# Router logits: from token tiles as the stationary operand to router columns in four column groups

## The chip, the cores and the metric

The kernel runs on one core of one Trainium2 chip. The metric is the time of one launch on the device in microseconds; a kernel's time is the median of its runs.

## The reference

One step of a hybrid decoder trunk with two layers over 264 tokens (256 of a prompt, 8 samples), 1024 features. Each layer is a mixer (HGRN2 and pooling) with an output projection, then a feed-forward part: a dense SwiGLU in layer 0, and in layer 1 a mixture that takes the best 2 of 8 experts for every token. What the change touches is the first line of the mixture:

```python
def moe(h, router, wg, wu, wd):
    logits = (h @ router).astype(jnp.float32)      # (tokens, 1024) @ (1024, 8)
    top_v, top_i = lax.top_k(logits, TOP_K)
    gates = jax.nn.softmax(top_v, axis=-1)
    combine = jnp.sum(jax.nn.one_hot(top_i, N_EXPERTS, dtype=jnp.float32) * gates[..., None], axis=-2)
    y = jnp.zeros_like(h)
    for e in range(N_EXPERTS):
        y = y + combine[..., e:e + 1].astype(h.dtype) * swiglu(h, wg[e], wu[e], wd[e])
    return y
```

## The kernel before

Features lie on partitions: x is `xT`, eight tiles (kt = 0 to 7) of 128 features by 264 tokens. Weights come as units of f32, are split by ScalarE into a rounded part `w_hi` and by VectorE into a rest `w_lo`, and TensorE multiplies with three products of each (hi by hi, hi by lo, lo by hi). The order of work on every engine is written out by hand, and engines wait for one another through counting semaphores.

The stage in question is the output projection of layer 1 (`out1`). Its eight units each make one feature tile of x. Units 0 to 3 end in `out_part` (line 1634), units 4 to 7 run in `weight_pass` (lines 1490 to 1492); unit n writes to `bank[n % 4]`. After every unit VectorE adds the result to `xT` (line 1213), and in its next step `scale_m` (line 1204) makes `scaled_m`, that tile times the norm's gains. VectorE also splits the coming units (line 987; the first expert unit at line 1034), and GpSimd and ScalarE update the samples' states at the same time. The function `beside_out` (line 1680) puts more work behind each unit n on TensorE: `route_tile(kt)` and, from n = 5 on, `turn_tokens(n - 5)`.

`route_tile(kt)` (line 1657) waits for scaled tile kt and multiplies it with the router: three matmuls, one for each 88 tokens, with 128x88 of the tokens as the stationary operand and 128x8 of the router moving (line 1664). All eight tiles add up in `bank[7]`, 88 tokens on partitions by 3 x 8 logits. Tiles 0 and 1 come after unit 3, tile 2 after unit 4 and so on, tile 5 after unit 7; tiles 6 and 7 come behind the pass. `turn_tokens(n)` (line 1669) transposes 4 x 128 features of 88 tokens; group 0 waits for four scaled tiles, and groups 3 to 5 stand behind the last routing tile. ScalarE rounds a turned group to `h_hi` (line 645), VectorE makes the rest `h_lo` (`rest_of_tokens`, line 1249).

Then VectorE, in one queue: it waits for `routed`, copies the logits (line 1268), ranks them in four steps (lines 1275 to 1278), makes `chosen` (line 1279), two groups of `rest_of_tokens`, and `slot` (line 1287), for which TensorE has counted the chosen in three matmuls (lines 1735 to 1739) behind the first two of eight sums of squares (`sum_m`, line 1728). TensorE's next count (line 1743) waits for `slot`. From `slot` VectorE marks the places of tokens (line 1294), and TensorE gathers the tokens of each expert (line 1762); VectorE makes the rest of those (`packed`, line 1256). The product of the first expert unit (line 1790) waits for the first such rest. From there to the tail TensorE works through 8 experts.

Of the kernel before, what the change touches and what calls it, by code (L numbers as in the profile page):

```python
# [9 lines left out]
T = SEQ + DEC  # L10
# [31 lines left out]
C_LOWER = C_PICK + 4 * DEC  # L42
C_COLS = C_LOWER + N_EXPERTS * N_EXPERTS

# [29 lines left out]
def build_program(nc, a, o):  # L74
# [9 lines left out]
    with ctx:  # L84
        def sb(name, shape, dt=f32):
            return ctx.enter_context(nc.sbuf_tensor("sb_" + name, shape, dt))
# [28 lines left out]

        router = sb("router", [128, KT, N_EXPERTS])
        logits = sb("logits", [128, 3, N_EXPERTS])
# [84 lines left out]
        turner = at("turner", [128, 3, ROWS + 4 * N_EXPERTS], 120448, f32r)  # L202
        gate_parts = turner[:, :, ROWS:].rearrange("p i (e q) -> p i e q", q=4)
        greater = at("greater", [128, 3, N_EXPERTS, N_EXPERTS], 41728)
        equal = at("equal", [128, 3, N_EXPERTS, N_EXPERTS], 42496)
# [84 lines left out]

        CHOSEN, LONGEST, GAP, HALVED, ROUTED = 6, 9, 18, 26, 27
        H_BANKS = (4, 5, 6, 0, 1, 2)
# [663 lines left out]
        def _(dve):  # L956
# [304 lines left out]
            def step_of(ins, last=True):  # L1261

                ins.then_inc(route, 1)
                steps[0] += 1
                if last:
                    dve.wait_ge(route, steps[0])
            dve.wait_ge(routed, 1)
            step_of(dve.tensor_copy(logits[tok, :, :], bank[7][tok, 0:3 * N_EXPERTS].rearrange("p (i e) -> p i e", i=3)))

# [11 lines left out]
            for n in (1, 2):  # L1281
# [4 lines left out]
            dve.wait_ge(route, CHOSEN)  # L1286
            step_of(dve.scalar_tensor_tensor(slot[tok, :, :].rearrange("p i e -> p (i e)"), bank[7][tok, 32:32 + 3 * N_EXPERTS], 1.0,
                                             chosen[tok, :, :].rearrange("p i e -> p (i e)").bitcast(f32), ALU.add, ALU.mult))
# [10 lines left out]
            dve.wait_ge(counted, 1)  # L1299
            step_of(dve.tensor_reduce(longest[:, :], bank[7][:, 64:64 + N_EXPERTS], AX.X, ALU.max))  # L1300
            step_of(dve.tensor_copy(longest_i[:, :], longest[:, :]), last=False)
# [162 lines left out]
        def _(pe):  # L1464
# [41 lines left out]
            for layer in range(DEPTH):  # L1506
# [150 lines left out]
                def route_tile(kt):  # L1657

                    if kt == 0:
                        pe.wait_ge(tail_copied, L + 1)  # L1660
                        pe.wait_ge(router_in, 16)
                    pe.wait_ge(scaled_done, kt + 1)
                    for i, (t0, rows) in enumerate(TOKEN_TILES):
                        mm = pe.matmul(bank[7][0:rows, N_EXPERTS * i:N_EXPERTS * (i + 1)], scaled_m[:, kt, t0:t0 + rows], router[:, kt, :],
                                       start=(kt == 0 and i == 0), stop=(kt == KT - 1), skip_group_check=True)
                    if kt == KT - 1:
                        mm.then_inc(routed, 1)

                def turn_tokens(n):
# [10 lines left out]
                def beside_out(it, s):  # L1680
# [12 lines left out]
                    n = 4 * it + s  # L1693
                    for kt in {3: (0, 1), 4: (2,), 5: (3,), 6: (4,), 7: (5,)}.get(n, ()):
                        if L:
                            route_tile(kt)
# [27 lines left out]
            def sum_m(kts):  # L1724

                for kt in kts:
# [7 lines left out]
            width = N_EXPERTS * 3  # L1734
            pe.matmul(bank[7][:, 32:32 + width], before_r[0:ROWS, :], chosen[0:ROWS, :, :].rearrange("p i e -> p (i e)"), start=True, stop=False,
                      skip_group_check=True)
            pe.matmul(bank[7][:, 32 + N_EXPERTS:32 + width], ones_r[0:ROWS, :], chosen[0:ROWS, 0, :].unsqueeze(1).broadcast_to([ROWS, 2, N_EXPERTS]),
                      start=False, stop=False, skip_group_check=True)
            pe.matmul(bank[7][:, 32 + 2 * N_EXPERTS:32 + width], ones_r[0:ROWS, :], chosen[0:ROWS, 1, :], start=False, stop=True,
                      skip_group_check=True).then_inc(placed, 1)  # L1740
            for i in range(3):
                pe.wait_ge(route, CHOSEN + 1)
                mm = pe.matmul(bank[7][:, 64:64 + N_EXPERTS], ones_r[0:ROWS, :], chosen[0:ROWS, i, :], start=(i == 0), stop=(i == 2))
            mm.then_inc(counted, 1)
# [163 lines left out]
def constants():  # L1908
# [38 lines left out]
def layouts(inputs):  # L1947
# [14 lines left out]
        "pool_w_cols": v["pool_w"].transpose(0, 2, 1, 3),  # L1962
        "router_cols": v["router"][0].reshape(KT, 128, N_EXPERTS).transpose(1, 0, 2),
        "consts": constants(),
# [27 lines left out]
```

## Time and profile before

| | us |
|---|---|
| median of 3 runs | 862.3 (862.11 to 862.82) |
| profiled execution, device time | 862.83 |
| profiled execution, span from first to last instruction | 860.7 |
| TensorE busy in it | 840.1 |
| VectorE busy | 680.5 |
| ScalarE busy | 569.7 |
| GpSimd busy | 172.9 |

In the rows below PE is TensorE (PEld its weight loads), DVE is VectorE, ACT is ScalarE, POOL is GpSimd; L1664 is line 1664 of the kernel. A timeline row gives start, duration, engine, line, operation, output and inputs, the stationary size as rows*columns, the moving shape, a count of merged records and, in brackets, how long the engine had been idle and who ended that.
### The profile page before, as it was taken

Reading aid. Unit: us, or ns where it says so; the run is one execution under the profiler, and the core shown is the slowest. Engines: PE = TensorE matmul, PEld = TensorE weight load, DVE = VectorE, ACT = ScalarE, POOL = GpSimd, SP = SyncE. Lnnn points to the kernel's source line nnn. Section 1 sums busy time; section 2 is a strip of 40 time slices with the busy share of each in tenths; the row PEclk is TensorE's granted clock in tenths of the full one; section 3 lists DMA queues with packets and bytes.
Section 4 is the critical chain, followed back from the end, with each engine's and each line's share of the span. In section 5 each row is a group of like instructions: output and inputs, shape, how many; then the busy total and the mean of one; then the engine's idle time right before and its main releaser. Section 6 shows DMA issues by size and latency. Waiting matters only on the chain.

```text
span 860.7 us, 14479 instructions
## 1 busy us (share of the span) xinstructions
PE 840.1 (98%) x5535; PEld 736.8 (86%) x5535; DVE 680.5 (79%) x845; ACT 569.7 (66%) x703; POOL 172.9 (20%) x149
## 2 busy tenths in 40 slices
PE   5999999999999999999999999999999999999996
PEld 5999899999999999998988777777777777777776
DVE  5899578777665547886787889898998989898964
ACT  6856666454544347556947878786978787787742
POOL 4432085556411123222700000000000000000001
PEclk9999999999999999999999999999999999999997
DMA  8842168555677536334494999899999999999911
GB/s 300 314 162 81 68 210 279 187 176 186 234 281 273 191 97 220 124 99 172 135 312 154 372 371 414 321 405 357 386 376 358 390 344 415 319 422 321 396 44 51
DMA packets 52404, 222.01 MB, mean 258 GB/s; under 512 B 6208, under 2 KB 6336, under 8 KB 51694
## 3 DMA queue, kind: packets, MB, share of 16 engines
q1 hardware_dynamic: 50670, 209.61, 66.6%
q0 software_dynamic: 960, 9.50, 3.0%
q10 hardware_dynamic: 720, 2.18, 0.6%
q8 instruction: 35, 0.57, 0.3%
q14 instruction: 19, 0.16, 0.1%
HBM read 214.25 MB, written 7.47 MB: 258 GB/s over the span
## 4 chain that ended last, share of the span: by engine, by line
PE 91%; ACT 3%; DVE 3%; issue 1%; POOL 1%; DMA 1%; DVEq 0%; ACTq 0%; POOLq 0%
PE bank L1790 42%; PE bank L1490 12%; PE bank L1491 12%; PE bank L1492 12%; PE bank L1517 2%; PE bank L1846 2%; PE bank L1634 2%; PE bank L1570 1%; PE bank L1762 1%; PE bank L1799 1%; ACT sb_w_hi L570 1%; POOL at_square L428 1%; DVE sb_w_lo L1034 1%; DMA sb_raw<-in_in_units_dram 1%; PE bank L1728 0%
## 5 line engine op out<-in xcount | busy, mean ns | idle before, releaser
L987 DVE TENSOR_TENSOR sb_w_lo<-sb_raw,sb_w_hi 128x1024 fp32r<-128x1024 f32 (+1 forms) x116 | 170.7, 1473 | 63.6 <-ACT sb_w_hi L570 62.3
L1490 PE MATMUL bank<-at_act_hi,sb_w_hi 128*128 128x264 f32 x672 | 193.8, 288 | 8.2 <-DVE sb_w_lo L987 8.2
L570 ACT ACTIVATE sb_w_hi<-sb_raw 128x1024 fp32r<-128x1024 f32 (+1 forms) x116 | 127.1, 1102 | 105.7 <-PE bank L1492 101.8
L1491 PE MATMUL bank<-at_act_lo,sb_w_hi 128*128 128x264 f32 x672 | 191.2, 284 | 0.0
L1492 PE MATMUL bank<-at_act_hi,sb_w_lo 128*128 128x264 f32 x672 | 191.0, 284 | 0.0
L1790 PE MATMUL bank<-sb_w_hi,at_packed 128*96 128x512 f32 (+1 forms) x768 | 189.5, 375 | 0.5 <-issue 0.2
L1034 DVE TENSOR_TENSOR sb_w_lo<-at_raw_e,sb_w_hi 128x1408 fp32r<-128x1408 f32 (+1 forms) x112 | 159.8, 1447 | 26.1 <-ACT sb_w_hi L638 26.0
L638 ACT ACTIVATE sb_w_hi<-at_raw_e 128x1408 fp32r<-128x1408 f32 (+1 forms) x112 | 139.1, 1242 | 38.0 <-PE bank L1790 37.9
L1034 DVE TENSOR_TENSOR sb_w_lo<-sb_raw,sb_w_hi 128x1408 fp32r<-128x1408 f32 (+1 forms) x104 | 149.8, 1479 | 16.5 <-ACT sb_w_hi L638 16.5
L1790 PEld LDWEIGHTS bank<-sb_w_hi,at_packed 128*96 128x96 f32 x768 | 122.3, 161 | 38.6 <-issue 0.6
L638 ACT ACTIVATE sb_w_hi<-sb_raw 128x1408 fp32r<-128x1408 f32 (+1 forms) x104 | 130.1, 1259 | 32.6 <-PE bank L1790 32.1
L1490 PEld LDWEIGHTS bank<-at_act_hi,sb_w_hi 128*128 128x128 f32 x672 | 127.4, 190 | 8.3 <-DVE sb_w_lo L987 8.2
L1491 PEld LDWEIGHTS bank<-at_act_lo,sb_w_hi 128*128 128x128 f32 x672 | 127.5, 190 | 0.1
L1492 PEld LDWEIGHTS bank<-at_act_hi,sb_w_lo 128*128 128x128 f32 x672 | 126.8, 189 | 0.0
L1790 PE MATMUL bank<-sb_w_lo,at_packed 128*96 128x512 f32 (+1 forms) x384 | 102.1, 374 | 0.0
L556 POOL TENSOR_TENSOR at_square_f<-at_square_f 128x264 f32<-128x264 f32 x5 | 3.7, 748 | 415.3 <-ACT at_square_f L935 414.7
L1790 PEld LDWEIGHTS bank<-sb_w_lo,at_packed 128*96 128x96 f32 x384 | 61.9, 161 | 19.9
L1790 PE MATMUL bank<-sb_w_hi,at_hid_hi 128*96 128x512 f32 x176 | 55.1, 395 | 0.6 <-DVE at_hid_lo L1355 0.6
L1790 PE MATMUL bank<-sb_w_hi,at_hid_lo 128*96 128x512 f32 x176 | 54.8, 392 | 0.0
L1790 PE MATMUL bank<-sb_w_lo,at_hid_hi 128*96 128x512 f32 x176 | 54.6, 391 | 0.0
L1492 PE MATMUL bank<-at_ffn_hi,sb_w_lo 128*128 128x264 f32 x176 | 50.1, 284 | 0.0
L1490 PE MATMUL bank<-at_ffn_hi,sb_w_hi 128*128 128x264 f32 x176 | 50.0, 284 | 0.0
(271 smaller groups left out, 1276.6 us busy)
## 6 DMA issues: line engine op xcount, KB each, us to landing
sb_raw<-in_moe_w_up_dram SPq DMA_DIRECT2D x36, 704.0 KB, 7.0
at_raw_e<-in_moe_w_down_dram SPq DMA_DIRECT2D x49, 512.0 KB, 7.0
at_raw_e<-in_moe_w_gate_dram SPq DMA_DIRECT2D x35, 704.0 KB, 8.7
sb_raw<-in_up_units_dram SPq DMA_DIRECT2D x44, 512.0 KB, 3.3
sb_raw<-in_moe_w_gate_dram SPq DMA_DIRECT2D x29, 704.0 KB, 8.5
sb_raw<-in_in_units_dram SPq DMA_DIRECT2D x39, 512.0 KB, 3.9
sb_raw<-in_moe_w_down_dram SPq DMA_DIRECT2D x39, 512.0 KB, 5.2
at_raw_e<-in_moe_w_up_dram SPq DMA_DIRECT2D x28, 704.0 KB, 6.1
```

Source lines behind the costliest of these rows:

```text
L428: gp.tensor_tensor(square[:, to:to + width, :], square[:, to:to + width, :], square[:, of:of + width, :], ALU.add).then_inc(squared, 1)
L570: act.activation(w_hi[s][:, 0:kts, :], raw[s][:, 0:kts, :], ACT.Copy).then_inc(hi_done, 1)
L638: act.activation(w_hi[u % SPLIT_RING][:, 0:kts_cols, :], raw_e[raw_slot(j, turn)][:, 0:kts_cols, :], ACT.Copy).then_inc(moe_hi, 1)
L987: dve.tensor_tensor(w_lo[s][:, 0:kts, :], raw[s][:, 0:kts, :], w_hi[s][:, 0:kts, :].bitcast(f32), ALU.subtract).then_inc(lo_done, 1)
L1034: dve.tensor_tensor(lo, raw_e[raw_slot(j, turn)][:, 0:kts_cols, :], hi.bitcast(f32), ALU.subtract).then_inc(moe_lo, 1)
L1490: pe.matmul(out[:, 0:T], w_hi[s][:, k, :], hi[:, c, :], start=(c == 0), stop=False)
L1491: pe.matmul(out[:, 0:T], w_hi[s][:, k, :], lo[:, c, :], start=False, stop=False)
L1492: mm = pe.matmul(out[:, 0:T], w_lo[s][:, k, :], hi[:, c, :], start=False, stop=(c == halves * kts - 1))
L1517: mm = pe.matmul(bank[score_bank(i)][:, 128 * h:128 * (h + 1)], left(h), right(h), start=True, stop=True)
L1634: mm = pe.matmul(bank[s][:, 0:T], w[s][:, k, :], x[:, k, :], start=(k == HEADS and n == 0), stop=(k == HEADS - 1 and n == 2))
L1790: mm = pe.matmul(bank[first_bank + p][0:CAP, 0:width], s, w[:, c0:c0 + width], start=(k == 0 and n == 0), stop=(k == last and n == 2))
L1846: mm = pe.matmul(bank[kt][:, 0:T], packed[0:CAP, PLACES[e], half, 128 * kt:128 * (kt + 1)], slot_hot[0:CAP, e, :], start=(e == 0 and half ...
```

## The change

The router becomes the stationary operand and the tokens stream. For feature tile kt the stationary operand is 32 columns, `router[:, kt:kt + 4, :]`, of which the first eight are this tile's router columns and the rest those of the next three tiles (the router array gets three more tiles of zeros at its end). It is put into the column group 32 * (kt % 4) of the array, and its 264 results go to the 32 partitions of that group in `bank[7]`; tiles 4 to 7 add to what tiles 0 to 3 left. So every quadrant of partitions holds two of the eight tiles, experts on partitions. `router` tiles 0 to 3 stand after unit 6, 4 and 5 after unit 7, 6 and 7 behind the pass as before.

VectorE copies the 128x264 to `expert_rows`; `logits_by_token` then multiplies it on TensorE, 88 tokens at a time, with a constant that has a one where partition % 32 is the expert. That adds the four quadrants, drops the columns that don't belong, and brings tokens to partitions. It stands after turned group 4. The logits go to columns 288 and on of `bank[7]`, and the later counts move by 288 columns too; VectorE's step numbers grow by one.

```diff
-        router = sb("router", [128, KT, N_EXPERTS])
+        router = sb("router", [128, KT + 3, N_EXPERTS])
...
+        expert_rows = at("expert_rows", [128, T], 43264)
...
             dve.wait_ge(routed, 1)
-            step_of(dve.tensor_copy(logits[tok, :, :], bank[7][tok, 0:3 * N_EXPERTS].rearrange("p (i e) -> p i e", i=3)))
+            step_of(dve.tensor_copy(expert_rows[:, :], bank[7][:, 0:T]), last=False)
+            dve.wait_ge(routed, 2)
+            step_of(dve.tensor_copy(logits[tok, :, :], bank[7][tok, 288:288 + 3 * N_EXPERTS].rearrange("p (i e) -> p i e", i=3)))
...
                     pe.wait_ge(scaled_done, kt + 1)
-                    for i, (t0, rows) in enumerate(TOKEN_TILES):
-                        mm = pe.matmul(bank[7][0:rows, N_EXPERTS * i:N_EXPERTS * (i + 1)], scaled_m[:, kt, t0:t0 + rows], router[:, kt, :],
-                                       start=(kt == 0 and i == 0), stop=(kt == KT - 1), skip_group_check=True)
+                    rows = slice(32 * (kt % 4), 32 * (kt % 4 + 1))
+                    mm = pe.matmul(bank[7][rows, 0:T], router[:, kt:kt + 4, :].rearrange("p k e -> p (k e)"), scaled_m[:, kt, :],
+                                   start=(kt < 4), stop=(kt >= 4), skip_group_check=True, tile_position=(0, rows.start))
                     if kt == KT - 1:
                         mm.then_inc(routed, 1)
+
+                def logits_by_token():
+
+                    pe.wait_ge(route, 1)
+                    for i, (t0, rows) in enumerate(TOKEN_TILES):
+                        mm = pe.matmul(bank[7][0:rows, 288 + N_EXPERTS * i:288 + N_EXPERTS * (i + 1)], expert_rows[:, t0:t0 + rows],
+                                       consts[:, C_EACH:C_COLS], start=True, stop=True)
+                    mm.then_inc(routed, 1)
...
-                    for kt in {3: (0, 1), 4: (2,), 5: (3,), 6: (4,), 7: (5,)}.get(n, ()):
+                    for kt in {6: (0, 1, 2, 3), 7: (4, 5)}.get(n, ()):
                         if L:
                             route_tile(kt)
                     if L and n >= 5:
...
                     for n in range(3, 6):
                         turn_tokens(n)
+                        if n == 4:
+                            logits_by_token()
...
+    c[:, C_EACH:C_COLS] = i[:, None] % 32 == e[None, :]
```

## Rows read from the trace of the kernel before

**Rows 1.** The page: busy time of TensorE, and the chain by engine.
```profile
PE 840.1 (98%) x5535; PEld 736.8 (86%) x5535; DVE 680.5 (79%) x845; ACT 569.7 (66%) x703; POOL 172.9 (20%) x149
...
PE 91%; ACT 3%; DVE 3%; issue 1%; POOL 1%; DMA 1%; DVEq 0%; ACTq 0%; POOLq 0%
```
**Rows 2.** Waits of TensorE, 415 to 860 us: total, times, longest.
```profile
PE bank L1762 <- DVE at_packed L1256: 0.5, 1, 0.5
PE bank L1790 <- issue: 0.2, 1, 0.2
```
**Rows 3.** Timeline of TensorE, 415 to 437 us.
```profile
415.13 0.56 PE L1664 MATMUL bank<-sb_router,at_scaled_m 128*88 128x8 f32 x6
416.59 0.64 PE L1664 MATMUL bank<-sb_router,at_scaled_m 128*88 128x8 f32 x6 [0.90 <-DVE at_scaled_m L1204]
417.08 0.37 PE L1490 MATMUL bank<-at_mix_hi,sb_w_hi 128*128 128x264 f32 x1
...
423.88 0.61 PE L1677 MATMUL bank<-sb_consts,at_scaled_m 128*88 128x128 f32 x4
424.25 0.37 PE L1490 MATMUL bank<-at_mix_hi,sb_w_hi 128*128 128x264 f32 x1
...
427.25 0.56 PE L1664 MATMUL bank<-sb_router,at_scaled_m 128*88 128x8 f32 x6
...
431.02 0.56 PE L1664 MATMUL bank<-sb_router,at_scaled_m 128*88 128x8 f32 x6
431.44 0.61 PE L1677 MATMUL bank<-sb_consts,at_scaled_m 128*88 128x128 f32 x4
431.89 1.03 PE L1664 MATMUL bank<-sb_router,at_scaled_m 128*88 128x8 f32 x12
432.78 1.49 PE L1677 MATMUL bank<-sb_consts,at_scaled_m 128*88 128x128 f32 x12
434.10 1.06 PE L1728 MATMUL bank<-at_square_m,sb_consts 128*128 128x264 f32 x4
435.04 0.25 PE L1735 MATMUL bank<-sb_chosen,sb_before_r 88*128 88x24 f32 x1
...
436.23 0.50 PE L1743 MATMUL bank<-sb_chosen,sb_ones_r 88*128 88x8 f32 x3 [0.72 <-DVE sb_slot L1287]
```
**Rows 4.** Timeline of VectorE, 421 to 442 us.
```profile
421.96 1.14 DVE L1204 TENSOR_SCALAR at_scaled_m<-sb_xT,sb_vecs 128x264 f32<-128x264 f32 x1
...
428.18 2.72 DVE L1034 TENSOR_TENSOR sb_w_lo<-sb_raw,sb_w_hi 128x1408 fp32r<-128x1408 f32 x1
...
431.69 0.36 DVE L1204 TENSOR_SCALAR at_scaled_m<-sb_xT,sb_vecs 128x264 f32<-128x264 f32 x1
...
432.96 0.18 DVE L1268 COPY sb_logits<-bank 88x24 f32<-88x24 f32 x1 [0.32 <-PE bank L1664]
...
434.72 0.17 DVE L1279 TENSOR_SCALAR sb_chosen<-sb_rank 88x24 fp32r<-88x24 f32 x1
434.81 1.28 DVE L1249 TENSOR_TENSOR at_h_lo<-bank,at_h_hi 88x512 fp32r<-88x512 f32 x2
436.01 0.17 DVE L1287 SCALAR_TENSOR_TENSOR sb_slot<-bank,sb_chosen 88x24 f32<-88x24 f32 x1
...
441.21 1.02 DVE L1256 TENSOR_TENSOR at_packed<-bank,at_packed 128x384 fp32r<-128x384 f32 x2
```
**Rows 5.** A stretch: length, busy PE, PEld, DVE, ACT, POOL (records), PEclk, DMA, GB/s.
```profile
415.00:424.00 9.00, 8.10 (x76) 8.01 (x75) 8.96 (x10) 9.00 (x26) 9.00 (x6) 1.00 0.61 190
```
**Rows 6.** TensorE at the tail; stretches with length, busy time (records), PEclk, DMA, GB/s.
```profile
845.75 4.56 PE L1846 MATMUL bank<-at_slot_hot,at_packed 96*128 96x264 f32 x36
851.04 2.16 PE L1899 MATMUL bank<-sb_consts,at_square_f 128*88 128x1 f32 x18 [0.72 <-DVE sb_xT L1419]
...
851.60:851.80 0.20, 0.20 (x5) 0.83 0.00 0
851.80:852.00 0.20, 0.20 (x3) 0.50 0.00 0
```

More of the change, by code:

```diff
@@ L42 @@
 C_LOWER = C_PICK + 4 * DEC
-C_COLS = C_LOWER + N_EXPERTS * N_EXPERTS
+C_EACH = C_LOWER + N_EXPERTS * N_EXPERTS
+C_COLS = C_EACH + N_EXPERTS
 V_MIX, V_FFN, V_FINAL, V_LB, V_HG, V_POOL = 0, 16, 32, 40, 48, 56
@@ L289, in build_program @@
         PIECES = ((0, 512), (512, 512), (1024, 384))
-        CHOSEN, LONGEST, GAP, HALVED, ROUTED = 6, 9, 18, 26, 27
+        CHOSEN, LONGEST, GAP, HALVED, ROUTED = 7, 10, 19, 27, 28
         H_BANKS = (4, 5, 6, 0, 1, 2)
@@ L1286, in _ @@
             dve.wait_ge(route, CHOSEN)
-            step_of(dve.scalar_tensor_tensor(slot[tok, :, :].rearrange("p i e -> p (i e)"), bank[7][tok, 32:32 + 3 * N_EXPERTS], 1.0,
+            step_of(dve.scalar_tensor_tensor(slot[tok, :, :].rearrange("p i e -> p (i e)"), bank[7][tok, 320:320 + 3 * N_EXPERTS], 1.0,
                                              chosen[tok, :, :].rearrange("p i e -> p (i e)").bitcast(f32), ALU.add, ALU.mult))
@@ L1299, in _ @@
             dve.wait_ge(counted, 1)
-            step_of(dve.tensor_reduce(longest[:, :], bank[7][:, 64:64 + N_EXPERTS], AX.X, ALU.max))
+            step_of(dve.tensor_reduce(longest[:, :], bank[7][:, 352:352 + N_EXPERTS], AX.X, ALU.max))
             step_of(dve.tensor_copy(longest_i[:, :], longest[:, :]), last=False)
@@ L1734, in _ @@
             width = N_EXPERTS * 3
-            pe.matmul(bank[7][:, 32:32 + width], before_r[0:ROWS, :], chosen[0:ROWS, :, :].rearrange("p i e -> p (i e)"), start=True, stop=False,
+            pe.matmul(bank[7][:, 320:320 + width], before_r[0:ROWS, :], chosen[0:ROWS, :, :].rearrange("p i e -> p (i e)"), start=True, stop=False,
                       skip_group_check=True)
-            pe.matmul(bank[7][:, 32 + N_EXPERTS:32 + width], ones_r[0:ROWS, :], chosen[0:ROWS, 0, :].unsqueeze(1).broadcast_to([ROWS, 2, N_EXPERTS]),
+            pe.matmul(bank[7][:, 320 + N_EXPERTS:320 + width], ones_r[0:ROWS, :], chosen[0:ROWS, 0, :].unsqueeze(1).broadcast_to([ROWS, 2, N_EXPERTS]),
                       start=False, stop=False, skip_group_check=True)
-            pe.matmul(bank[7][:, 32 + 2 * N_EXPERTS:32 + width], ones_r[0:ROWS, :], chosen[0:ROWS, 1, :], start=False, stop=True,
+            pe.matmul(bank[7][:, 320 + 2 * N_EXPERTS:320 + width], ones_r[0:ROWS, :], chosen[0:ROWS, 1, :], start=False, stop=True,
                       skip_group_check=True).then_inc(placed, 1)
@@ L1742, in _ @@
                 pe.wait_ge(route, CHOSEN + 1)
-                mm = pe.matmul(bank[7][:, 64:64 + N_EXPERTS], ones_r[0:ROWS, :], chosen[0:ROWS, i, :], start=(i == 0), stop=(i == 2))
+                mm = pe.matmul(bank[7][:, 352:352 + N_EXPERTS], ones_r[0:ROWS, :], chosen[0:ROWS, i, :], start=(i == 0), stop=(i == 2))
             mm.then_inc(counted, 1)
@@ L1962, in layouts @@
         "pool_w_cols": v["pool_w"].transpose(0, 2, 1, 3),
-        "router_cols": v["router"][0].reshape(KT, 128, N_EXPERTS).transpose(1, 0, 2),
+        "router_cols": np.pad(v["router"][0].reshape(KT, 128, N_EXPERTS).transpose(1, 0, 2), ((0, 0), (0, 3), (0, 0))),
         "consts": constants(),
```

## The prediction

> **What bounds the kernel now.** I read the page first: TensorE is busy for 98% of the span and the chain that ended last runs through it for 91% [rows 1]. Then the waits of TensorE from 415 us to the end: between the routing and the tail there are a few tenths here and there, the longest waits on packed tokens 0.5 us [rows 2]. So from the moment the expert loop has begun, TensorE is dense, and whatever shifts its start shifts the end by the same amount. The change lies in the stage before it, the output projection of layer 1 and the routing, 415 to 442 us, and there I read the timelines of TensorE and VectorE side by side.
>
> What is to be seen there. A projection unit (24 records) takes 3.00 us, 424.25 to 427.25; the routing of one feature tile (three matmuls, six records) takes 0.42, 431.02 to 431.44; turning four tiles of tokens takes 0.45, 431.44 to 431.89, and 0.44 in a row of three, 432.78 to 434.10 [rows 3]. TensorE waits twice: 0.90 us for the second scaled tile at 416.59, and 0.72 us for the slot numbers at 436.23 [rows 3]. The second is the one that matters. VectorE reads the logits at 432.96, 0.04 after the last routing matmul ends at 432.92. It then ranks them in steps that wait for one another, starts the choice at 434.72, computes two token remainders (1.28 us) and makes the slot numbers at 436.01 [rows 4]. TensorE waits for these, and from there VectorE goes on without a hole to the first packed remainder at 441.21 [rows 4], for which the first expert product waits 0.2 us [rows 2]. So the end of the kernel hangs on the moment at which logits by token can be read: 432.92 now. The sum below is the shift of that moment.
>
> **Part 1: routing leaves units 3 to 5.** Unit 3 ends at 415.13 and unit 4 starts at 417.08 [rows 3]; between lie two routing tiles and the 0.90 us wait. Both go, and unit 4 starts 1.95 us earlier. The routing tile after unit 4 goes as well, so unit 5 would end at 415.13 + 2 x 3.00 = 421.1 us. But the next thing in TensorE's queue is the first turning of tokens, which asks for four scaled tiles, and VectorE starts the fourth at 421.96 and takes 1.14 us, until 423.10 [rows 4]. VectorE is busy for 8.96 of the 9 us from 415 to 424 [rows 5] and waits for TensorE nowhere in them, so this time stays. The turning moves from 423.88 only to 423.15, and the 2.0 us won become a hole. With the 0.45 us of turning and 3.00 of unit 6, unit 6 ends at 426.60 instead of 427.25: 0.65 won.
>
> **Part 2: four streams after unit 6.** From the end of unit 6 to the end of unit 7 it was 431.02 - 427.25 = 3.77 us, with one routing tile of 0.42 in it [rows 3], so 3.35 without. The new burst (call it X4) stands in its place: unit 7 ends at 426.60 + X4 + 3.35 = 429.95 + X4. The trace shows no matmul in a column group. The nearest row is the sum of squares: an f32 product of 264 columns with a full stationary tile is two records, four of them start at 434.10 and the next work at 435.04 [rows 3], 0.235 us a record with one change of shape included. Ends of the price: no overlap between groups, eight records, X4 = 1.88; four complete streams at once, two records deep, X4 = 0.47. I take the middle, as a supposition: in the rows each record follows the one before it in program order, and a product's second record uses the same columns as its first, so it comes after that. Then only the second record of one group and the first of the next run together, five slots instead of eight: X4 = 1.18, and for a pair three slots instead of four, X2 = 0.70. Unit 7 ends at 431.13 (now 431.02).
>
> The Trainium skill, "TensorE: Matmul & The Clock Gate", Part 3, says that matmuls start and end strictly in program order; by that the five slots follow, but no run here shows it yet. The Trainium skill, "TensorEngine Tiling (Array Packing)", Key Properties, also says that changing the tiling mode drains the engine, which speaks against the change; no run here shows that yet.
>
> A change between column groups and the full array is not in the trace; the nearest row is a routing tile that starts on an empty engine, 0.49 us (416.59 to 417.08) against 0.42 [rows 3]. So emptying and refilling costs some 0.07, and seven such changes (in and out of three bursts, one around the closing products) at most 0.5 us. The 0.235 of a record has one change in it already, so I put nothing more into the sum and keep the 0.5 for the upper end of the range.
>
> **Part 3: the last two pairs.** After unit 7 come the pair of tiles 4 and 5 (X2), a turning (0.45) and the pair 6 and 7 (X2). Tile 7 needs the last scaled tile, which VectorE ends at 431.69 + 0.36 = 432.05 [rows 4], 1.03 after unit 7. VectorE's long split before it (2.72 us from 428.18 [rows 4]) starts with unit 6's end some 0.65 earlier and so ends before unit 7 does; it isn't late. The streams end at 431.13 + 0.70 + 0.45 + 0.70 = 432.98. Before, the routing ended at 432.92: nothing is won here.
>
> **Part 4: what is added behind.** VectorE copies 128x264 out of PSUM, at most 0.4 us (its scaling of the same shape takes 0.36 [rows 4]); meanwhile TensorE turns two more groups, 2 x 0.44 = 0.88, so the copy is covered. If the cover were gone the copy would be seen with its 0.4. Only then come the three closing products, in TensorE's queue behind those two turnings: loads of 88 columns, a few moving ones, six records, the same shape as a routing tile, 0.42. So logits by token are there 0.88 + 0.42 = 1.30 us after the streams end, where they were there at once. Queued behind the new wait of VectorE are the ranking and the two token remainders; the remainders could fill it but stand after the choice, so VectorE idles. TensorE's cover behind the closing product, one turning (0.44) and the sums (0.94), is shorter than the 1.93 us from the logits to the end of the choice (434.72 + 0.17 [rows 4]), so it waits there, but this wait is part of the same chain and not an addition.
>
> **Sum.** 432.98 + 1.30 = 434.28 against 432.92: +1.36 us. The larger constants and router arrays are loaded at the start, in transfers that are needed only 400 us later; nothing. The profiled execution took 862.83 us with its span of 860.7; it lies 0.5 above the median of 862.3. The shift is the same in either, so the forecast is 862.3 + 1.36 = 863.7.
>
> **Rivals.**
> No overlap at all: the groups don't run side by side and the change doesn't do what it says. X4 = 1.88 and X2 = 0.94: unit 7 ends at 431.83, the streams at 431.83 + 0.94 + 0.45 + 0.94 = 434.16, the logits at 435.46, +2.54: 864.8, slower. It decides as soon as f32 records of different groups exclude each other. For it: every record in this trace follows the next at the full price of its columns. Against it: nothing that the trace shows.
>
> Complete overlap: X4 = X2 = 0.47. Unit 7 ends at 430.42; tile 7 waits for its scaled tile until 431.50, the streams end at 431.97, the logits come at 433.27, +0.35: 862.7. The Trainium skill's tiling page ("TensorEngine Tiling (Array Packing)", Key Properties) states that tiles run their loads and matmuls in parallel; no row here shows it, and its rule alone would give this case.
>
> The clock: TensorE now gets a hole of 2.0 us before 423.15, and a thin stretch around the choice. At the end of the trace dense work stops at 845.75 + 4.56 = 850.31, some one-column products follow from 851.04, and the granted clock goes from 1.00 to 0.50 (1.2 GHz) near 851.7 [rows 6]. Against it: the stretch from 415.13 to 417.08 is as thin [rows 3], and 415 to 424 us stays at 1.00 [rows 5]. If the clock falls in the new hole, unit 6 takes 6.00 instead of 3.00: +3.0 on top, 866.7.
>
> The hole doesn't come: if VectorE had the fourth scaled tile before 421.1, the 2.0 us would be kept and, with complete overlap, 860.7 would be reached. VectorE's unbroken row of work speaks against it.
>
> **How the numbers follow.** Five slots 0.38, no overlap 0.29, complete overlap 0.18, the clock 0.10, the hole absent 0.05. A measurement of this kernel tells about 0.2% from no change, 1.7 us: the bounds are 860.6 and 864.0. Five slots lie inside unless the mode changes add 0.35 us (0.30 inside, 0.08 slower), complete overlap inside (0.18), no overlap almost always outside (0.25 slower, 0.04 inside), the clock slower (0.10), the absent hole 0.04 faster and 0.01 inside. Together faster 0.04, same 0.53, slower 0.43. The range from 862.4 to 865.3 takes in the two ends of X and up to 0.5 for mode changes, and leaves out the clock, the absent hole and a rest of the complete overlap.
>
> **What the profile after would show.** Right: a hole of some 2.0 us before the first turning, with a scaled tile as releaser; unit 7 ending near 431.1; stream records in a burst of about 1.2 us for four; closing products 0.9 after the last stream; VectorE waiting for them before the logits; everything later moved by about 1.4 us. The stream records' start distances tell the three prices apart: 0.235 each, or pairs together, or all four groups together. Wrong, if the first turning isn't held by the scaled tile, if the shift at the slot numbers isn't the shift at the end, or if the granted clock leaves 1.00 before the tail.

## The result and the profile after

The changed kernel takes 866.1 us (median of 6 runs, 863.4 to 867.4) against 862.2: a ratio of 1.0043, 95% interval [1.0033, 1.0054]. It is slower by 3.9 us, beyond the upper end of the forecast. Its six runs differ by more than the change that was forecast: one took 863.4 at a mean granted clock of 0.997, the other five 865.4 to 867.4 at 0.991 to 0.995. The profiled execution took 866.7 us (0.991) with a span of 864.6, where before had 860.7; the rows below are from it. Lines have moved: the token turning is L1689, the streams L1668, the closing product L1677, the counts around the choice L1749 and L1757, the first expert product L1804.

The timeline of TensorE from 422 to 446 us, which answers to [rows 3]:

```profile
422.89 0.95 PE L1689 MATMUL bank<-sb_consts,at_scaled_m 128*88 128x128 f32 x4 [2.15 <-DVE at_scaled_m L1206]
423.50 0.57 PE L1494 MATMUL bank<-at_mix_hi,sb_w_hi 128*128 128x264 f32 x1
...
427.89 0.66 PE L1668 MATMUL bank<-at_scaled_m,sb_router 128*32 128x264 f32 x8
428.48 0.64 PE L1689 MATMUL bank<-sb_consts,at_scaled_m 128*88 128x128 f32 x4
...
431.95 0.64 PE L1668 MATMUL bank<-at_scaled_m,sb_router 128*32 128x264 f32 x4
432.52 0.64 PE L1689 MATMUL bank<-sb_consts,at_scaled_m 128*88 128x128 f32 x4
433.09 0.64 PE L1668 MATMUL bank<-at_scaled_m,sb_router 128*32 128x264 f32 x4
433.66 1.07 PE L1689 MATMUL bank<-sb_consts,at_scaled_m 128*88 128x128 f32 x8
434.57 0.56 PE L1677 MATMUL bank<-sb_consts,at_expert_rows 128*88 128x8 f32 x6
...
437.25 0.25 PE L1749 MATMUL bank<-sb_chosen,sb_before_r 88*128 88x24 f32 x1 [0.76 <-DVE sb_chosen L1283]
...
438.44 0.50 PE L1757 MATMUL bank<-sb_chosen,sb_ones_r 88*128 88x8 f32 x3 [0.72 <-DVE sb_slot L1291]
...
445.06 0.98 PE L1804 MATMUL bank<-sb_w_hi,at_packed 128*96 128x512 f32 x3
```

VectorE's two copies; the second answers to the logits row of [rows 4]:

```profile
433.77 0.43 DVE L1270 COPY at_expert_rows<-bank 128x264 f32<-128x264 f32 x1 [0.30 <-PE bank L1668]
435.17 0.18 DVE L1272 COPY sb_logits<-bank 88x24 f32<-88x24 f32 x1 [0.96 <-PE bank L1677]
```

The hole that was forecast is there: TensorE stands still for 2.15 us, until the fourth scaled tile. But then unit 6 runs from 423.50 to 427.89, 4.4 us instead of 3.0. The stretches of TensorE (length, busy time with records, PEclk, DMA share, GB/s) show why:

```profile
422.00:423.00 1.00, 0.11 (x1) 1.00 0.35 84
423.00:424.00 1.00, 1.00 (x6) 0.51 0.93 349
425.00:426.00 1.00, 1.00 (x6) 0.50 0.01 6
426.00:427.00 1.00, 1.00 (x9) 0.79 0.00 0
427.00:428.00 1.00, 1.00 (x13) 1.00 0.00 0
...
440.00:441.00 1.00, 1.00 (x5) 0.54 0.96 406
442.00:443.00 1.00, 1.00 (x5) 0.50 0.00 0
443.00:444.00 1.00, 1.00 (x6) 0.75 0.00 0
```

The granted clock fell to 0.50 (1.2 GHz) as the hole ended and stood there until 426.4; a second time it fell near 440, after the thin stretch around the choice (waits of 0.76 and 0.72 us with small matmuls between), and came back near 443.5.

Where the 3.9 us of the two profiled spans lie, by the same step in both traces:

| step | before | after | difference |
|---|---|---|---|
| VectorE's head scaling ahead of the projection (L1193, after L1195) | 405.29 | 404.91 | -0.38 |
| end of unit 6 | 427.25 | 427.89 | +0.64 |
| logits by token are read | 432.96 | 435.17 | +2.21 |
| count behind the slot numbers | 436.23 | 438.44 | +2.21 |
| first expert product | 441.87 | 445.06 | +3.19 |
| first sum of the tail (L1419, after L1423) | 845.24 | 849.52 | +4.28 |
| span | 860.7 | 864.6 | +3.9 |

Four things are in it that the sum of the forecast didn't have: something before the projection is shorter, the clock takes its share twice, the experts, whose code is the same, take 1.1 us more (404.46 from the first expert product to the first sum of the tail, against 403.37), and the tail is 0.4 us shorter (15.08 from its first sum to the end, against 15.46). The experiments part these.

### The profile page after: what moved, and what is told of

It reads as the page before. It is cut to its first block, busy times and chain, and to the rows that moved or that the text cites. A ratio compares the mean times of both kernels' runs of the same rounds, so it can differ in the third digit from the quotient of the medians.

```text
span 864.6 us, 14428 instructions
## 1 busy us (share of the span) xinstructions
PE 842.7 (97%) x5509; PEld 737.1 (85%) x5509; DVE 680.0 (79%) x846; ACT 569.9 (66%) x703; POOL 172.9 (20%) x149
## 4 chain that ended last, share of the span: by engine, by line
PE 91%; DVE 4%; ACT 3%; issue 1%; DMA 1%; DVEq 0%; ACTq 0%
PE bank L1804 41%; PE bank L1494 12%; PE bank L1495 12%; PE bank L1496 12%; PE bank L1521 2%; PE bank L1860 2%; PE bank L1638 2%; PE bank L1776 1%; PE bank L1574 1%; DVE sb_w_lo L989 1%; PE bank L1813 1%; DVE sb_w_lo L1036 1%; DMA sb_raw<-in_in_units_dram 1%; ACT sb_w_hi L572 0%; PE bank L1630 0%
## 5 line engine op out<-in xcount | busy, mean ns | idle before, releaser
L1804 PE MATMUL bank<-sb_w_hi,at_packed 128*96 128x512 f32 (+1 forms) x768 | 190.4, 377 | 0.2 <-DVE at_packed L1258 0.2
L1804 PEld LDWEIGHTS bank<-sb_w_hi,at_packed 128*96 128x96 f32 x768 | 122.6, 161 | 39.3 <-DVE at_packed L1258 0.6
L1804 PE MATMUL bank<-sb_w_lo,at_packed 128*96 128x512 f32 (+1 forms) x384 | 102.2, 375 | 0.0
L1804 PEld LDWEIGHTS bank<-sb_w_lo,at_packed 128*96 128x96 f32 x384 | 61.9, 161 | 19.3
L1804 PE MATMUL bank<-sb_w_hi,at_hid_hi 128*96 128x512 f32 x176 | 55.0, 393 | 0.6 <-DVE at_hid_lo L1359 0.6
L1804 PE MATMUL bank<-sb_w_lo,at_hid_hi 128*96 128x512 f32 x176 | 54.9, 393 | 0.0
L1804 PE MATMUL bank<-sb_w_hi,at_hid_lo 128*96 128x512 f32 x176 | 54.9, 393 | 0.0
```

What stands on the lines that cost most here:

```text
L1804: mm = pe.matmul(bank[first_bank + p][0:CAP, 0:width], s, w[:, c0:c0 + width], start=(k == 0 and n == 0), stop=(k == last and n == 2))
```

## The experiments

The clock theory: TensorE's hole and the thin stretch let the clock fall, and each fall costs. Its rival, the path theory: the longer way to the logits (copy, turnings, closing product) makes all of it, and the slow clock is covered.

**Filling the hole.** Sixteen products whose results nobody reads go ahead of the first turning.

```diff
+                def fill(count, b):
+                    for _ in range(count):
+                        pe.matmul(bank[b][:, 0:T], mix_hi[:, 0, 0:128], mix_hi[:, 0, :], start=True, stop=True)
...
+                    if L and n == 5:
+                        fill(16, 5)
                     if L and n >= 5:
                         turn_tokens(n - 5)
```

> The changed kernel, with 16 products of 128x264 (results unused, into a bank that is free then) put on TensorE ahead of the first turning of tokens, where the changed kernel's TensorE stood still for 2.15 us; they cost 16 x 0.12 = 1.9 us that nothing waits for. Clock theory: the granted clock fell to 0.50 twice in the profiled run (423.0 to 426.4 and 440.1 to 443.5 us), each fall cost some 1.5 us, and the first comes from this hole. Then the first fall goes, unit 6 takes 3.0 us again, and the median falls from 866.1 to about 864.6; the second fall stays in part of the runs. Path theory: the 3.9 us come from the longer way to the logits (copy, two turnings, closing products) alone, and the slow clock costs only TensorE time that VectorE covers. Then it stays at 866.

Measured: 865.1 us; one run of five at 863.15, the other four from 865.1 to 865.4. The run at 863.15 was profiled. TensorE does more work and is done earlier:

```profile
422.89 0.61 PE L1689 MATMUL bank<-sb_consts,at_scaled_m 128*88 128x128 f32 x4 [0.21 <-DVE at_scaled_m L1206]
...
426.33 0.66 PE L1668 MATMUL bank<-at_scaled_m,sb_router 128*32 128x264 f32 x8
...
436.88 0.50 PE L1764 MATMUL bank<-sb_chosen,sb_ones_r 88*128 88x8 f32 x3 [0.72 <-DVE sb_slot L1291]
...
442.51 0.84 PE L1811 MATMUL bank<-sb_w_hi,at_packed 128*96 128x512 f32 x3 [0.27 <-issue]
```

and on VectorE, where the logits are read:

```profile
433.61 0.18 DVE L1272 COPY sb_logits<-bank 88x24 f32<-88x24 f32 x1 [0.97 <-PE bank L1677]
```

The turning starts at 422.89 as in the changed kernel, and unit 6 ends 1.56 us earlier (426.33 against 427.89). That is the price of the first fall. From the count to the first expert product it is 5.63 us, as before (441.87 - 436.23 = 5.64), where the changed kernel has 6.62: the second fall, absent in this execution, costs 0.98. This fill doesn't touch the stretch around the choice, so that the second fall is absent here isn't its work: of the six profiled executions with that stretch and no fill in it, two show the fall (the changed kernel and one below).

**Filling both.** As above, and 6 and 5 such products ahead of the two waits around the choice.

```diff
             sum_m(range(2))
+            fill(6, 4)
             pe.wait_ge(plain_rounded, 2)
             pe.wait_ge(route, CHOSEN)
...
+            fill(5, 4)
             for i in range(3):
                 pe.wait_ge(route, CHOSEN + 1)
```

> As with the first hole filled, and also 6 and 5 such products ahead of the two waits around the choice and the slot numbers, where TensorE stood still for 0.76 and 0.72 us. Clock theory: no fall before the tail, about 862.8 (the way to the logits, +0.4 to +0.9, is all that is left), and the spread of the runs (863.4 to 867.4) shrinks to under 1 us. Path theory: 866 as before, since the way is the same.

Measured: 863.65 us (863.0 to 865.0, 11 runs), ratio to before 1.0020 [1.0011, 1.0029]. Work that is of no use takes 2.4 us off the changed kernel. The path theory falls as an account of all of it. The spread of 2.0 us stayed larger than expected; no trace shows what the four runs above 864 did. The profiled one was at 863.0 with the clock at 1.00 up to the tail.

**Half of the fill.** With the choice's stretch filled, 8 products instead of 16 ahead of the turning.

> The changed kernel with the stretch around the choice filled, and the first hole filled by 8 products instead of 16, so that TensorE stands still for 1.1 us instead of 0.2. Clock theory: it depends on how long TensorE is idle, so falls get rarer than with the whole hole; a time between 863.6 (both filled) and 865.2 (one fall in each run), by runs with and without a fall. If any stop of TensorE ahead of the turning is enough, one fall in each run, 865.2.

Measured: 863.8 us (863.1 to 865.7, 11 runs), no different from the whole fill. In the profiled run TensorE stood still for 1.19 us and the clock stayed:

```profile
422.85 0.61 PE L1689 MATMUL bank<-sb_consts,at_scaled_m 128*88 128x128 f32 x4 [1.19 <-DVE at_scaled_m L1206]
```

```profile
423.00:424.00 1.00, 1.00 (x10) 1.00 0.85 310
424.00:425.00 1.00, 1.00 (x11) 1.00 0.72 299
```

So it isn't any stop that costs; 2.15 us did, and 1.19 didn't in this execution. How it went in the other ten runs no trace shows. In all the profiled executions the fall goes with the long hole: the four with one of 2.15 to 2.17 us (the changed kernel, and below the places alone, one column group and the old addresses) have the fall behind it, the ten others don't.

**The places alone.** The kernel before with its own products at the new places.

```diff
-                    for kt in {3: (0, 1), 4: (2,), 5: (3,), 6: (4,), 7: (5,)}.get(n, ()):
+                    for kt in {6: (0, 1, 2, 3), 7: (4, 5)}.get(n, ()):
```

> The kernel before, with its own three products for each tile, but the tiles at the new places: 0 to 3 after unit 6, 4 and 5 after unit 7. No streams, no closing product. Clock theory: the hole ahead of the first turning is there (about 2 us) and the clock falls behind it in most runs. The way: unit 6 ends 0.65 earlier, four tiles at 0.42 instead of one, so unit 7 ends at 431.6, the logits come at 433.8 instead of 432.9, +0.8; with a fall +2.3: 863.1 without and 864.5 with a fall, most runs near the second. Path theory: 863.1 in all runs.

Measured: 864.2 us, ratio 1.0021 [1.0012, 1.0030]; four of eleven runs from 862.65 to 862.76 (mean granted clock 0.997), seven from 863.8 to 865.4 (0.993 to 0.995). In the profiled run, of the second kind, the hole and the fall behind it:

```profile
423.26 1.05 PE L1677 MATMUL bank<-sb_consts,at_scaled_m 128*88 128x128 f32 x4 [2.17 <-DVE at_scaled_m L1204]
```

```profile
424.00:425.00 1.00, 1.00 (x7) 0.50 1.00 411
```

The hole belongs to the places, not to the streams. Its fall costs the old products about the same: the turning and unit 6 take 4.83 us (423.26 to 428.09), where before has 3.37 (423.88 to 427.25).

**The products alone.** The changed kernel with the tiles at the places of before (the dictionary above, the other way round).

> The changed kernel's streams and closing product, but the tiles at the places of before (0 and 1 after unit 3, then one after each unit). Clock theory: no hole of 2 us, no first fall; a lone stream costs about 0.5 instead of 0.42, so unit 7 ends some 0.4 later, and the logits come some 1.4 later than before: 863.6; the thin stretch around the choice stays, and where the clock falls there it is 865.0. Path theory: the closing part carries the 3.9 us, 866.

Measured: 865.7 us; one run of five at 864.4, four from 865.5 to 866.7. In the profiled run (864.4, no fall) the logits are read at 434.92 and the count stands at 438.20: with the 0.3 that this execution was earlier at the head scaling (405.02), the way is 2.2 us longer than before, where 1.4 was expected. A lone stream, with nothing beside it, takes 0.57 us to the next turning (423.63 to 424.20) instead of the 0.42 of a routing tile. The other runs are 1.1 to 2.3 above this one. A fall around the choice (0.98) or an earlier one in the tail (up to 1.3, below) would do that; no trace shows which it was.

**One column group.** All eight streams in the first group, so that none can run beside another.

```diff
-                    rows = slice(32 * (kt % 4), 32 * (kt % 4 + 1))
+                    rows = slice(0, 32)
...
-                                   start=(kt < 4), stop=(kt >= 4), skip_group_check=True, tile_position=(0, rows.start))
+                                   start=(kt == 0), stop=(kt == KT - 1), skip_group_check=True, tile_position=(0, rows.start))
...
-    c[:, C_EACH:C_COLS] = i[:, None] % 32 == e[None, :]
+    c[:, C_EACH:C_COLS] = i[:, None] == e[None, :]
```

> The changed kernel with all eight streams in the first column group, so that no two can run side by side; the closing product's constant picks the first quadrant only. It prices the side-by-side run: in the changed kernel four streams took 0.59 us and a pair 0.57. If these are the groups running at once, four take 8 x 0.22 = 1.76 plus some 0.1, a pair 0.9, and the logits come 1.2 + 0.3 + 0.3 = 1.8 us later than in the changed kernel. If a narrow stationary operand alone made the streams cheap, four stay near 0.6.

Measured: 866.75 us (three runs). The four streams:

```profile
427.89 1.97 PE L1668 MATMUL bank<-at_scaled_m,sb_router 128*32 128x264 f32 x8
429.79 0.64 PE L1689 MATMUL bank<-sb_consts,at_scaled_m 128*88 128x128 f32 x4
```

1.90 us to the next work against 0.59 in four groups, and 1.01 against 0.57 for a pair (433.26 to 434.27). The logits are read 2.19 us later than in the changed kernel (437.36 against 435.17), which is 1.31 + 2 x 0.44. So the groups do run side by side. How, shows in the changed kernel's stretches of line 1668 alone (length, busy time with the records that are running):

```profile
427.90:428.00 0.10, 0.10 (x4) 0.10 (x8) 1.00 0.00 0
428.00:428.10 0.10, 0.10 (x4) 0.04 (x6) 1.00 0.00 0
428.10:428.20 0.10, 0.10 (x8) 0.00 (x0) 1.00 0.00 0
428.40:428.50 0.10, 0.10 (x4) 0.00 (x0) 1.00 0.00 0
```

(The second pair of numbers is the weight loads, all eight in the first two tenths.) Four records run from the start, the other four join at 428.1, about 0.235 us later, which is the price of one record. Two deep and four wide, the complete overlap. By the medians the whole kernel lost only 0.7 of the 2.2 us: its profiled run had no fall around the choice (5.63 to the first expert product), and its tail was 0.9 shorter (14.18).

**The addresses.** The kernel before with the two arrays grown as in the change, and all work the same.

```diff
-C_COLS = C_LOWER + N_EXPERTS * N_EXPERTS
+C_COLS = C_LOWER + N_EXPERTS * N_EXPERTS + N_EXPERTS
...
-        router = sb("router", [128, KT, N_EXPERTS])
+        router = sb("router", [128, KT + 3, N_EXPERTS])
```

> The kernel before with nothing but the two arrays grown as in the change: eight more columns of constants (32 bytes a partition) and three more tiles of router (96 bytes), unused. All work is the same; what lies behind them in SBUF moves by 32 or 128 bytes. With the first hole filled, the changed kernel reached the first expert product only 1.0 us later than before (from the same point of the layer before), but one turn of an expert took 46.81 us instead of 46.67, over seven turns 1.0 us more, and the stage before the routing was 0.4 us shorter. Address theory: the moved addresses do that, so this kernel shows 46.81 a turn and is some 0.6 us slower than before, 862.8. Rival: the streams or the slow clock leave something behind (another order of transfers, of engines) that lasts through the experts; then this kernel has 46.67 a turn and 862.2.

Measured: 862.6 us against 862.1, ratio 1.0007 [0.9998, 1.0017], too little for the times to tell. The trace tells it. VectorE's gate products of two experts that follow one another, in before and then in this kernel:

```profile
538.96 1.92 DVE L1348 SCALAR_TENSOR_TENSOR at_act_e<-bank,sb_slot_scale,at_act_e 96x512 f32<-96x512 f32 x3
585.64 1.93 DVE L1348 SCALAR_TENSOR_TENSOR at_act_e<-bank,sb_slot_scale,at_act_e 96x512 f32<-96x512 f32 x3
```

```profile
538.62 1.92 DVE L1348 SCALAR_TENSOR_TENSOR at_act_e<-bank,sb_slot_scale,at_act_e 96x512 f32<-96x512 f32 x3
585.45 1.92 DVE L1348 SCALAR_TENSOR_TENSOR at_act_e<-bank,sb_slot_scale,at_act_e 96x512 f32<-96x512 f32 x3
```

46.68 us a turn against 46.83; from the first to the eighth expert 325.73 (492.49 to 818.22) against 326.77 (492.04 to 818.81), 1.04 us more, while the head scaling comes 0.43 earlier (404.86). Both marks of the changed kernel are there with no stream in the program. The mark in the experts holds in every trace: from the first expert product to the first sum of the tail it is 404.3 to 404.5 us in the eight kernels with both arrays grown, and 403.3 to 403.4 in the six others. The mark ahead of the projection is less firm: seven of the eight have the head scaling at 404.77 to 405.02, but one (the turning behind unit 6, below) at 405.30, among the 405.20 to 405.63 of the others.

> The kernel before with only the constants grown by eight columns (32 bytes a partition), the router array as it was, so everything behind the constants moves by 32 bytes. It parts the address effect: with both arrays grown the stages ahead of the routing were 0.43 us shorter and one turn of an expert 46.82 us instead of 46.67. If the weights' tiles (moved by 32 in both) do both, then again 0.4 shorter and 46.82 a turn, 862.6. If the tokens' tiles (moved by 128 there, by 32 here) decide, one of the two differs.

Here only the constants grow, everything behind them moves by 32 bytes. Measured: 861.7 us, ratio 0.9997 [0.9988, 1.0006]; the turn is 46.68 (538.88 to 585.56), the head scaling at 405.20. Nearly nothing is left of either mark. So the 32 bytes by which the split weights' tiles (`w_hi`, `w_lo`) move don't do it alone; it takes the growth of the router array as well. Behind that array lie, among others, the tokens' tiles and five of the nine tiles for the experts' raw weights, which move by 128 bytes. The router array grown alone wasn't run, and by what way the moved tiles slow a turn isn't settled.

> The changed kernel with every tile at its address of before: the router array keeps its eight tiles (the streams of tiles 5 to 7 have 24, 16 and 8 columns instead of 32), and the eight columns for the closing product lie in an old scratch tile, loaded in layer 0. Streams, closing product, places and holes as in the change. Address theory: 46.67 us a turn again, 1.0 us less there and 0.4 more ahead of the routing; clock falls as in the change; so about 865.4 where the change has 866.1, and 862.8 in a run without a fall. Rival: 46.81 a turn and no difference to the change.

The other way round, the changed kernel with the addresses of before (the streams of tiles 5 to 7 are narrower for it, 24, 16 and 8 columns): 864.9 us (864.2 to 865.9, 6 runs), 1.2 below the changed kernel where 0.7 was expected; the turn is 46.68 (541.64 to 588.32), the head scaling at 405.39. The profiled run has the first fall (unit 6 ends at 428.35, the turning began at 423.37) and not the second, so the addresses aren't all of the 1.2.

**Another order.** Two more kernels ask whether the end hangs on the logits. In the changed kernel the first turning moves behind unit 6, so that no unit stands behind it while it waits:

```diff
-                    if L and n >= 5:
-                        turn_tokens(n - 5)
+                    if L and n >= 6:
+                        for m in ((0,), (1, 2))[n - 6]:
+                            turn_tokens(m)
```

> The changed kernel with the first turning of tokens behind unit 6 (after the four streams) instead of behind unit 5, the second and third behind unit 7. Nothing is filled; the hole goes because unit 6 no longer stands behind a turning that waits for the fourth scaled tile. Clock theory: no first fall. The way: unit 6 starts at 420.7, unit 7 ends near 427.7, the last scaled tile comes near 430.0 (VectorE's split is then the one that is late), the logits 1.5 us earlier than with the hole filled: 861.6 in runs without a fall, 863 with one at the choice. If the way to the logits were covered, the time would stay at 865.

Measured: 863.5 us; four of eleven runs from 862.2 to 862.4, seven from 863.4 to 864.1. Against the filled kernels the run without a fall gains 0.8 of the 1.5 expected: TensorE now waits 0.81 us for the last scaled tile. The profiled run is of the second kind, and in it the clock is at 0.50 from 437.4 to 440.8, after the thin stretch around the choice.

The kernel before, with its own products, gets the routing tiles one unit later and the turnings behind:

```diff
-                    for kt in {3: (0, 1), 4: (2,), 5: (3,), 6: (4,), 7: (5,)}.get(n, ()):
+                    for kt in {3: (0,), 4: (1,), 5: (2,), 6: (3, 4), 7: (5,)}.get(n, ()):
...
-                    if L and n >= 5:
-                        turn_tokens(n - 5)
+                    if L and n == 6:
+                        turn_tokens(0)
...
-                    for n in range(3, 6):
+                    for n in range(1, 6):
```

> The kernel before, with its own products, in another order: routing tile 0 after unit 3, 1 after 4, 2 after 5, 3 and 4 after 6, 5 after 7; the first turning after unit 6, the other five behind the last routing tile. No closing product, no copy, no hole: unit 4 no longer waits 0.9 us for the second scaled tile. From the rows: unit 7 ends near 429.6, the last scaled tile comes near 430.6, the logits are read near 431.1 instead of 432.96: 860.5, faster by 1.8 us. If the end does not hang on the moment at which the logits can be read, it stays at 862.2.

Measured: 862.15 us, ratio 1.0001 [0.9992, 1.0010]. A miss, and a useful one:

```profile
431.90 0.18 DVE L1268 COPY sb_logits<-bank 88x24 f32<-88x24 f32 x1
...
435.11 0.69 DVE L1249 TENSOR_TENSOR at_h_lo<-bank,at_h_hi 88x512 fp32r<-88x512 f32 x1 [0.68 <-ACT at_h_hi L645]
436.20 0.18 DVE L1287 SCALAR_TENSOR_TENSOR sb_slot<-bank,sb_chosen 88x24 f32<-88x24 f32 x1 [0.40 <-PE bank L1739]
```

The logits are read 1.06 us earlier than in [rows 4], the slot numbers 0.19 later. In between VectorE waits 0.68 for ScalarE's rounding of the third group, which stands in ScalarE's queue behind the rounding of the second and 1.7 us of squares; and the second turning had been put late:

```profile
432.37 0.60 ACT L645 ACTIVATE at_h_hi<-bank 88x512 fp32r<-88x512 f32 x1 [2.22 <-PE bank L1677]
432.87 1.73 ACT L849 ACTIVATE at_square_m<-sb_xT 128x1848 f32<-128x1848 f32 x1
```

With that one turning behind unit 7 (`if L and n >= 6: turn_tokens(n - 6)`, and `range(2, 6)` behind the pass):

> The kernel before in the new order of routing tiles and turnings, with one step mended: the second turning stands behind unit 7 and not behind the last routing tile. In the new order the logits were read 1.06 us earlier than before, but the slot numbers came no earlier, because VectorE waited 0.68 us for ScalarE's rounding of a turned group and TensorE 0.67 us for ScalarE's squares, which stand behind the rounding of the second group. If that queue of ScalarE was all that held it, the slot numbers now come about 1.0 us earlier than before and the time is 861.2. If something else holds them, it stays at 862.1.

```profile
432.03 0.18 DVE L1268 COPY sb_logits<-bank 88x24 f32<-88x24 f32 x1
433.88 1.28 DVE L1249 TENSOR_TENSOR at_h_lo<-bank,at_h_hi 88x512 fp32r<-88x512 f32 x2
435.08 0.17 DVE L1287 SCALAR_TENSOR_TENSOR sb_slot<-bank,sb_chosen 88x24 f32<-88x24 f32 x1
```

Measured: 860.5 us (860.3 to 860.9, 11 runs), ratio 0.9981 [0.9972, 0.9990], faster than both kernels. The slot numbers come 0.93 earlier than in [rows 4], and the first expert product 0.94 (440.93). In the profiled executions the rest lies in the tail, which is 14.21 us long here and 15.46 before. The last two lines of work on TensorE there, first in before (the one ahead of it is in [rows 6]), then in this kernel:

```profile
853.75 1.58 PE L1904 MATMUL bank<-sb_consts,sb_rstd_tok 88*128 88x88 f32 x6 [0.56 <-DVE sb_rstd_tok L1455]
```

```profile
850.00 1.54 PE L1899 MATMUL bank<-sb_consts,at_square_f 128*88 128x1 f32 x18 [0.74 <-DVE sb_xT L1419]
852.10 0.90 PE L1904 MATMUL bank<-sb_consts,sb_rstd_tok 88*128 88x88 f32 x6 [0.55 <-DVE sb_rstd_tok L1455]
```

In before the granted clock falls at 851.6, within the first of the two; here at 853.9, behind both. The same products cost 1.3 us less (2.16 and 1.58 against 1.54 and 0.90). So the tail is a third place where the clock falls, and the moment at which it falls moves the time by up to 1.3 us: over all traces the tail takes 14.1 to 15.5 us. A run's time alone therefore doesn't tell where its clock fell. The runs of before spread from 861.4 to 862.9, those of this kernel from 860.3 to 860.9; that the new order brings the later fall isn't shown, and what it is shown to win is the 0.94.

## Why the prediction was wrong

**The hole was priced at nothing.** Part 1 found it, with its place and length (2.0 us forecast, 2.15 measured, turning at 423.15 and 422.89), and charged nothing for what the clock does behind it. The clock stood among the rivals with a chance of 0.10, kept down by a stretch of before that I called as thin, 415.13 to 417.08. That was the step that failed: in that stretch TensorE was idle for 0.90 us and ran two routing tiles, here it was idle for all of 2.15. The two aren't alike, and the kernel with 1.19 us of idle time shows where the comparison would have been fair. The price of the rival was off the other way: all of unit 6 at half speed, 3.0 us; measured 1.56, since the clock came back after half of the unit. That its 866.7 lies near the measured 866.1 is luck. And a second place, the thin stretch around the choice, was named in the rival and not charged; it costs another 0.98 in the profiled run. Filling both takes 2.4 us off the median. The Trainium skill, "TensorE: Matmul & The Clock Gate", section "HAM oscillation", tells of a matmul kernel that loses its clock in the waits for transfers between its bursts. The trace agrees in kind, but the waits in that kernel are longer; here one of 2.15 us was enough, and the measurement decides.

**The larger arrays were priced at nothing.** The sum looked at their transfers only. But the tiles behind them moved: -0.4 us before the projection, +1.0 in the experts, +0.6 together by the trace of the kernel with the sizes alone (its median shows +0.4, within the noise).

**The way to the logits: the right sign, and a size that is close by luck, from terms that were off.** It is 1.03 us longer, worked out as the 2.21 at the count, plus the 0.38 that the execution was early, less the 1.56 of the fall; forecast was 1.36. The filled kernel, which has no fall there, gives the same: 428.71 us from the head scaling (404.90) to the logits (433.61), against 427.67 before. The five slots were wrong: four streams take 0.59, not 1.18, and a pair 0.57, not 0.70. My supposition that a second record stays ahead of the next group's first doesn't hold. The Trainium skill, "TensorE: Matmul & The Clock Gate", Part 3, has matmuls start strictly in program order, and from that, as I read it, followed the five slots; two deep and four wide in 0.59 us doesn't fit them, and here the measurement decides. The no-overlap price was right (1.88 forecast, 1.90 in one group).

The complete overlap, by my rival, should have brought only +0.35 (+0.30, if its last scaled tile is put 1.03 us behind unit 7, as in Part 3). The 0.7 more is around the bursts: each burst is 0.10 to 0.12 longer than its 0.47, the turning between the two pairs takes 0.57 to the next burst instead of 0.45, and the units ahead of a burst end about 0.1 later (the burst starts 0.21 behind the unit's last product at 427.68, where the unit's own products follow one another in 0.12). The weight loads behind a burst wait until it has streamed, which I had put at 0.07 for each change of mode and left to the upper end of the range. The unit's last product, and the loads behind the burst:

```profile
427.68 0.28 PE L1496 MATMUL bank<-at_mix_hi,sb_w_lo 128*128 128x264 f32 x1
...
428.48 0.38 PEld L1689 LDWEIGHTS bank<-sb_consts,at_scaled_m 128*88 128x88 f32 x4 [0.43 <-issue]
```

The matmul of that turning starts at 428.48 too; before, the loads of a turning began at 431.36, 0.08 ahead of their matmul at 431.44, while the routing tile still ran:

```profile
431.36 0.43 PEld L1677 LDWEIGHTS bank<-sb_consts,at_scaled_m 128*88 128x88 f32 x4
```

**Right were** the hole and its releaser, the copy hidden behind the turnings (433.77 to 434.20, closing product at 434.57), the closing product 0.9 behind the last stream (433.66 to 434.57), VectorE waiting 0.96 for it with nothing to do, and that from the slot numbers on every shift goes to the end: the slot numbers' shift reaches the first expert product whole wherever the clock stays (5.64 us before, 5.63 with the hole filled). One condition wasn't seen: the shift of the logits is the shift of the slot numbers only as long as ScalarE's rounded groups are there in time. For the change they were; for an earlier logit they weren't. And two of the prediction's own signs of being wrong came true: the clock left 1.00 before the tail, and the shift at the slot numbers (2.21) isn't the shift at the end (3.9).

The profiled 3.9 us add up from the parts: -0.38 ahead of the projection, 1.56 for the first fall, 1.03 for the way to the logits, 0.98 for the second fall, 1.09 in the experts, -0.38 in the tail.

## What to carry to other kernels

An idle stretch of the bounding engine isn't worth its length alone: ask what the clock does behind it, compare it with stretches that are idle for as long, not just thin, and remember that moving work together makes such a hole even where every single move is free. Before a matmul is made cheaper, ask what else of it the change moves: the places of the work, the addresses of everything behind a grown array, and the queue of the engine that feeds the next step. Where a stage hangs on one moment, the order of the work around it can be worth more than its price: the old products in a better order won 0.94 us there (1.8 by the medians, with the tail), the cheaper product at a bad place lost 3.9.

## What the runs showed of the hardware

- TensorE idle for 2.15 us, then dense: the granted clock is 0.50 from 423.0 to 426.4. It fell so in all four profiled executions with a hole of 2.15 to 2.17 us. With 1.19 us of idle time it stayed in the profiled run, and the median is that of the whole fill (863.8 against 863.65).
- The clock of the tail: the same last products of TensorE take 2.16 and 1.58 us when it falls at 851.6, within them, and 1.54 and 0.90 when it falls behind them.
- Four f32 products of 264 columns with 32 stationary columns, in four column groups: 0.59 us; in one group 1.90. Two in two groups 0.57, one alone 0.57 to the next work.
- Work behind such a burst starts its weight loads only when the burst has streamed, about 0.1 us lost at each end (0.21 instead of 0.12 into the burst, 0.59 instead of 0.47 through it).
- Two arrays grown, so that the tiles behind the second moved by 128 bytes in SBUF, with the same instructions: 46.83 us for a turn of an expert instead of 46.68, and 0.43 us less ahead of layer 1's projection (not in every such kernel). All tiles behind the first array moved by 32 bytes: 46.68 and 0.09.
